# Two causal attentions: the step at which a projected piece is copied out of PSUM, and the lead of the forget attention's maxima

### What does this kernel compute?

```python
def causal_block_attention(q, k, v, scale, log_f_cum=None):
    ...
        s = jnp.einsum('bqhd,bkhd->bhqk', q_i, k,
                       preferred_element_type=jnp.float32) * scale
        if log_f_cum is not None:
            s = s + (args[2][..., None].astype(jnp.float32) - f_t[:, :, None, :].astype(jnp.float32))
        ...
        s = jnp.where(mask, s, -jnp.inf)
        p = jax.nn.softmax(s, axis=-1)
        return jnp.einsum('bhqk,bkhd->bqhd', p.astype(v.dtype), v)

def mla_mixer(c_q, c_kv, k_r, pos, q_norm, kv_norm, w_q_up, w_kv_up):
    q = (rms_norm_2(c_q, q_norm) @ w_q_up).reshape(B, S, MLA_HEADS, MLA_QK)
    q_nope, q_rope = q[..., :MLA_NOPE], rope(q[..., MLA_NOPE:], pos)
    kv = (rms_norm_2(c_kv, kv_norm) @ w_kv_up).reshape(B, S, MLA_HEADS, MLA_NOPE + MLA_V)
    ...

def fox_mixer(q, k, v, f_logit, b_f):
    log_f = jax.nn.log_sigmoid(f_logit.astype(jnp.float32) + b_f.astype(jnp.float32))
    log_f_cum = jnp.cumsum(log_f, axis=1)
    ...
    out = causal_block_attention(qh, kh, vh, FOX_DIM ** -0.5, log_f_cum)
```

### Which lines change?

In the latent attention each copy out of PSUM and the split that follows it stand one step earlier in the lists of ScalarE and VectorE: at the end of the step in which TensorE makes the piece, no longer after the tile work of the next step. In the forget attention the same is done with the copies of v, its transposes, q and k; the maxima are taken five steps ahead in place of four, and the steps of the casts and of the low halves are moved to suit. TensorE's own list in the latent attention stays as it was, and no instruction is added or left out.

```diff
-    AV_LAG, MLA_LEAD, FOX_LEAD = 2, 5, 4
+    AV_LAG, MLA_LEAD, FOX_LEAD = 2, 5, 5
...
-    FOX_OUT = {6: "v", 8: "vt", 15: "q", 22: "k"}
+    FOX_OUT = {5: "v", 7: "vt", 14: "q", 21: "k"}
...
-    FOX_ACT = {2: ("q", 1), 4: ("k", 1), 5: ("v", 1), 12: ("q", 2), 15: ("v", 2), 18: ("k", 2)}
-    FOX_DVE = {1: ("bias", 1), 3: ("q", 1), 5: ("k", 1), 6: ("v", 1), 12: ("bias", 2), 13: ("q", 2), 16: ("v", 2), 19: ("k", 2)}
+    FOX_ACT = {2: ("q", 1), 3: ("k", 1), 5: ("v", 1), 13: ("q", 2), 15: ("v", 2), 17: ("k", 2)}
+    FOX_DVE = {2: ("bias", 1), 3: ("q", 1), 4: ("k", 1), 6: ("v", 1), 14: ("bias", 2), 15: ("q", 2), 16: ("v", 2), 18: ("k", 2)}
...
-        parts = {3: latent_q_nope, 4: latent_q_high, 5: latent_kv, 6: latent_k_high, 7: latent_v_high}
+        parts = {2: latent_q_nope, 3: latent_q_high, 4: latent_kv, 5: latent_k_high, 6: latent_v_high}
...
-        parts = {3: latent_rope, 5: latent_q_low, 7: latent_k_low, 8: latent_v_low}
+        parts = {2: latent_rope, 4: latent_q_low, 6: latent_k_low, 7: latent_v_low}
```

### What does the profiler show before the change?

One profiled execution on the slowest core, in us unless ns is written; L12 is line 12 of the kernel. 1 busy time (PEld: TensorE's weight loads), 2 busy tenths in 40 slices (PEclk: granted clock), 3 DMA queues, 4 the chain that ended last, 5 costly groups with the idle time before them and its releaser, 6 DMA issues.

```text
span 3511.1 us, 36546 instructions
## 1 busy us (share of the span) xinstructions
PE 3110.1 (89%) x14486; PEld 2558.9 (73%) x14486; DVE 1818.8 (52%) x1996; ACT 1112.7 (32%) x1688; POOL 1097.7 (31%) x426
## 2 busy tenths in 40 slices
PE   5888789999999999999697898799967679999897
PEld 4666568887878888888586777677756557788786
DVE  5788843112252444444666434677754656766543
ACT  2666720001131000000232223455542324544411
POOL 2111024444434444444245332111113122212152
PEclk9999999999989999999797998999988799999998
DMA  2000021112101111111012121100021110000131
GB/s 94 19 30 25 18 90 49 48 48 79 59 25 48 49 49 52 49 48 48 30 60 102 37 72 51 72 31 25 31 114 36 60 36 25 31 31 31 55 114 66
DMA packets 44570, 178.98 MB, mean 51 GB/s; under 512 B 4672, under 2 KB 5696, under 8 KB 43392
## 3 DMA queue, kind: packets, MB, share of 16 engines
q1 hardware_dynamic: 32976, 119.89, 10.7%
q10 hardware_dynamic: 11440, 56.89, 4.1%
HBM read 147.40 MB, written 29.36 MB: 50 GB/s over the span
## 4 chain that ended last, share of the span: by engine, by line
PE 75%; DVE 13%; ACT 6%; issue 5%; POOL 1%; DMA 0%; ACTq 0%; DVEq 0%; POOLq 0%; SPq 0%
PE ps L456 50%; PE ps L994 5%; PE aux L905 3%; PE ps L844 2%; PE ob L482 2%; PE ps L889 2%; PE ps L556 1%; PE ob L924 1%; PE aux L907 1%; PE ob L927 1%; PE ob L925 1%; PE aux L585 1%; DVE zb L1743 1%; DVE acc L1648 1%; PE ps L576 1%
## 5 line engine op out<-in xcount | busy, mean ns | idle before, releaser
L413 POOL TENSOR_TENSOR wh<-raw,con 128x1024 fp32r<-128x1024 f32 x211 | 513.6, 2434 | 2353.4 <-PE ps L456 1528.2
L415 POOL TENSOR_TENSOR wl<-raw,wh 128x1024 fp32r<-128x1024 f32 x211 | 583.9, 2767 | 16.6
L456 PE MATMUL ps<-hh,wh 128*128 128x512 f32 x1696 | 536.0, 398 | 36.6 <-DVE hl L1623 23.7
L456 PE MATMUL ps<-hl,wh 128*128 128x512 f32 x1696 | 530.1, 394 | 0.0
L456 PE MATMUL ps<-hh,wl 128*128 128x512 f32 x1696 | 529.3, 394 | 0.0
L456 PEld LDWEIGHTS ps<-hh,wh 128*128 128x128 f32 x1696 | 321.1, 192 | 109.4 <-issue 29.5
L456 PEld LDWEIGHTS ps<-hl,wh 128*128 128x128 f32 x1696 | 323.9, 191 | 69.0
L456 PEld LDWEIGHTS ps<-hh,wl 128*128 128x128 f32 x1696 | 323.1, 191 | 68.6
L1477 ACT ACTIVATE px<-aux 128x512 f32<-128x512 f32 (+3 forms) x288 | 141.7, 492 | 362.9 <-PE aux L909 272.8
L1623 DVE TENSOR_TENSOR px_l<-px,px_h 128x512 fp32r<-128x512 f32 (+3 forms) x288 | 184.6, 641 | 120.3 <-ACT px_h L1483 119.0
L1865 DVE TENSOR_TENSOR y_t<-y_t,ps 128x1024 f32<-128x1024 f32 x120 | 146.4, 1220 | 174.6 <-PE ps L456 174.6
(11 more groups left out here) (339 smaller groups left out, 6035.2 us busy)
## 6 DMA issues: line engine op xcount, KB each, us to landing
raw<-wall SPq DMA_DIRECT2D x211, 512.0 KB, 3.5
spill_x<-x_t ACTq DMA_DIRECT2D x2, 4096.0 KB, 12.1
spill_out<-ot ACTq DMA_DIRECT2D x16, 512.0 KB, 2.6
go<-spill_out ACTq DMA_DIRECT2D x16, 512.0 KB, 4.2
xold_t<-spill_x ACTq DMA_DIRECT2D x2, 4096.0 KB, 16.0
x_t<-xt SPq DMA_DIRECT2D x8, 512.0 KB, 8.6
spill_o<-op ACTq DMA_DIRECT2D x4, 1024.0 KB, 3.9
o_all<-spill_o ACTq DMA_DIRECT2D x2, 2048.0 KB, 11.4
```

The lines of the kernel that those rows point to most:

```text
L413: pool.tensor_tensor(wh[:, s, :, :], raw[:, s, :, :], ones.unsqueeze(1).broadcast_to([P, KT, P]), ALU.mult).then_inc(w_high, 1)
L415: pool.tensor_tensor(wl[:, s, :, :], raw[:, s, :, :], wh[:, s, :, :].bitcast(F32), ALU.subtract).then_inc(w_split, 1)
L456: m = pe.matmul(ps[:, w, a:b], lw[:, sl, k, :], r[:, i, a:b], start=(i == 0 and j == 0), stop=(i == len(ks) - 1 and j == 2))
```

### How fast was the old version?

| what | value |
|---|---|
| median of three runs | 3508.05 us |
| the profiled execution's own time | 3512.91 us |
| its span | 3511.1 us |
| PE busy | 3110.1 us (89%) |
| DVE busy | 1818.8 us (52%) |
| ACT busy | 1112.7 us (32%) |
| 2160 to 2550 us, the latent attention: PE, DVE, ACT busy; granted clock | 347.38, 271.47, 202.31 us of 390; 0.97 |
| 2917 to 3309 us, the forget attention: PE, DVE, ACT busy; granted clock | 367.13, 267.90, 194.58 us of 392; 1.00 |

### Faster or slower?

Change in run time: -0.2%.

The kernel after takes 3501.12 us, the median of 20 runs (3494.33 to 3506.44), against 3508.05 us for the kernel before in 20 runs (3504.22 to 3515.94). The ratio is 0.998, with a 95% interval of 0.9974 to 0.9986: 7 us faster, where 37 us had been forecast.

A forecast was written before the change was run, and what follows sets the result against it. The prediction took TensorE to set the pace in both attentions, losing time to short waits for pieces taken out too late. It summed 25 + 11 + 1 = 37 us, 3508 - 37 = 3471 us, 8 times in 10 between 3460 and 3488.

The forecast's parts named there:

- The copies in the latent attention: Latent attention: copies one step earlier remove three recurring TensorE waits of 7.9, 11.0 and 7.7 us; 25 us taken back.
- The row for the rotated query: Latent attention: TensorE's recurring wait for the rotated query, 7.9 us, one of three waits summing to 26.6 us.
- The lead of five: Forget attention: maxima one step earlier remove the scores' wait at the second half's first tile; 11 of 12.1 us.
- the 9.7 us of waits for maxima in the forget attention: Forget attention: waits for the maxima, partly from the loop's start and VectorE's queue; 1 us taken off.
- Nothing else should move.: Both attentions: same work and a nearly full granted clock before, so no change beyond the terms was expected.
- The other side that was named: ScalarE and VectorE held up waiting for pieces, exponentials late in 22 heads by about 1.5 us: 3520 us; slower 0.04.

### Why was the prediction wrong?

The forecast was 3471 us, 37 us below the 3508.05 us of before: 25 us in the latent attention, 11 us from the longer lead and 1 us from the maxima in the forget attention. The kernel took 3501.12 us. The direction was right, the size was not: the latent attention gave 18.4 us for 25, and the forget attention, which was to give 12 us, took 9.8 us more.

**The main cause.** In the forget attention VectorE makes the low half of the keys of the next pair's first head ahead of the reduction of that head's first row maximum, and TensorE cannot make the second maximum before that reduction. The change moved the key operations and the reduction together one step earlier, to a moment at which GpSimd splits a weight slab. Beside the split two VectorE operations that take 0.69 us each elsewhere took 2.33 and 2.74 us, one of them the cast of the keys, which had come after the split before. TensorE's second maximum therefore waits 4.2 us in each of four pairs of heads, where it had waited 1.2 us. Behind these waits, and behind shorter ones in the last pair, TensorE ran for a while at half its clock, which cost about 8 us more over the stage. The stage became 9.8 us longer (411.8 to 421.6 us) instead of 12 us shorter. With only those key operations moved three steps later in VectorE's list, the stage took 395.1 us and the whole kernel 3474.32 us; with only the split moved away, 403.1 us and 3483.03 us.

**The copies in the latent attention: right in kind, too large.** The prediction let copies made a step earlier remove three recurring waits of TensorE, for the rotated query, the copied keys and values, and the cast keys, 26.6 us in all. The trace shows them gone: only the 1.1 us of the first head are left. (The row for the rotated query, 7.9 us, is a wait for VectorE's rotation, which ended at 2506.19 us in the head that was read, and not for ScalarE's copy, which ended at 2505.50; both were moved.) The term was 25 us and measured 18.4 us (359.1 to 340.7 us): 25.5 us of waits went, 11.5 us of new ones came, and TensorE's busy time fell by 4.4 us, for which no run shows the cause. The eleven new waits, of 0.93 to 1.17 us each, are at the second maximum of a head: there VectorE now makes the low half of the keys ahead of the first maximum, and it works without a gap for 8.0 to 8.3 us at each change of heads. The prediction looked at VectorE's average, 271 of 390 us, and not at that stretch. Moving the low half of the keys by two steps there left the kernel at 3499.7 us: the wait only went to later maxima. The latent part of the change alone took 3487.88 us, 22 us below the 3510.23 us that the kernel before took on the chip of that run.

**The lead of five: right in what it was to remove.** The wait of the scores for the diagonal tile, of which 11 us were to go, was 12.1 us and is gone. With the lead of five and the key operations placed later, the forget attention ran 16.7 us shorter than before; what the lead alone brings, without the lists that moved with it, no run shows.

**The step that failed.** For the 9.7 us of waits for maxima in the forget attention the prediction took 1 us off and left the rest as it was, as belonging in part to the start of the loop and to VectorE's queue; that the change could lengthen this queue ahead of a maximum is not in it. In its place the waits for maxima over the stage rose from 10.3 to 25.2 us. Nothing in the prediction followed VectorE's list at the step to which the key operations and the maximum were moved, nor what GpSimd does beside it. The trace of before already had the sign: ahead of the same reduction two score operations took 1.88 and 1.99 us beside a split, in place of 0.69, and the second maximum waited 1.2 us.

**"Nothing else should move."** This step failed too: the granted clock over the forget attention was 1.00 before, 0.97 after, and 1.00 again with the key operations placed later or the split moved. TensorE's busy time there rose from 385.2 to 393.2 us for the same matmuls, and was 383.2 us in the first of these two runs and 384.8 us in the second.

**The other side that was named** had ScalarE and VectorE held up while they wait for a piece at the end of its step. That is not what cost the time; the delay came from VectorE's own operations and from GpSimd beside them. Its price does not add up either: 22 heads of 1.5 us beyond what is saved are 33 us, which gives 3541 us and not 3520.

### What carries over to other kernels?

When work is taken a step earlier, follow the list of every in-order engine at that step: what now stands ahead of the operation that the busiest engine waits for, and what runs beside it. Where an operation is slowed matters more than that it is: in the kernel after another split stretched two VectorE operations for the next queries to 2.8 and 3.3 us in five pairs of heads, and TensorE waited for neither. An average of 70% busy says nothing about the few microseconds around a change of heads, where one queue may have no gap at all. Several short waits can be cheaper than one long one of the same sum: TensorE's idle time in the forget attention was nearly the same before and after (26.6 and 28.4 us), and matmuls at half the clock, most of them behind the long waits, cost about 8 us more.

### What did the hardware show that was not expected?

**VectorE beside GpSimd.** The score operation with two SBUF inputs started 0.62 us after a split began and ended 0.54 us after it ended (3019.98 against 3019.44 us); the cast that came next ended 0.55 us after the second half of the split (3022.75 against 3022.20). Each behaved as if it did almost nothing until GpSimd was done. With the split moved away both took 0.69 us. The Trainium skill, "SBUF — State Buffer", section "SBUF: two separate sides", says that VectorE and GpSimd share a port pair under an exclusive lock, taken by VectorE operations in a 2-port mode or with two SBUF inputs (the latter only against a GpSimd operation that reads SBUF, as the split does), and that the one that comes second is blocked for the whole instruction of the other. By that rule the operation stands still until the split's instruction ends; the trace agrees, with 2.33 and 2.74 us in place of 0.69. The cast has one SBUF input, so the rule covers it only if it ran in a 2-port mode, which no row here shows.

**The clock behind a wait.** In the kernel after, four idle times of 4.2 us and one of 2.7 us were each followed by 3 to 5 us of work at a granted clock of 0.50, the lower of its two levels (1.2 of 2.4 GHz), and so were three waits of 0.39, 0.78 and 0.74 us that came close together. With the split moved away the four long waits were at most 0.59 us, and the one of 2.68 us was still there; the clock fell behind it too, about 0.6 us after the wait had ended:

```profile
3234.10:3237.40 3.30, 3.30 (x12) 2.81 (x11) 2.15 (x6) 0.87 (x2) 0.00 (x0) 0.50 0.00 0
```

The mean over that stage still reads 1.00, as one such stretch in 403 us is lost in the rounding. In the kernel before, a wait of 1.89 us was followed by one. With the key operations moved later the longest wait was 1.33 us, and no stretch at the lower clock followed. So the length of a single wait does not settle whether the clock falls (0.74 us, the last of three, with; 1.33 us without), and what decides it is left open.
